# First norm: the first rows of each chunk summed by TensorE in four column tiles

**Profiler page.** One profiled execution on the slowest core, in us unless ns is written; L12 is line 12 of the kernel. 1 busy time (PEld: TensorE's weight loads), 2 busy tenths in 40 slices (PEclk: granted clock), 3 DMA queues, 4 the chain that ended last, 5 costly groups with the idle time before them and its releaser, 6 DMA issues.

```text
span 1296.0 us, 20738 instructions
## 1 busy us (share of the span) xinstructions
PE 1253.4 (97%) x7190; PEld 1105.4 (85%) x7190; DVE 993.6 (77%) x1290; ACT 617.4 (48%) x875; POOL 50.3 (4%) x98
## 2 busy tenths in 40 slices
PE   5899899999999999999999999999999999999997
PEld 5788899998988888888888888888888888888886
DVE  4788799999898889688888797879777766545454
ACT  3335455555556644555444444444444444434342
POOL 0000100031130000000000000000000000000000
PEclk9789899999999999999999999999999999999999
DMA  9999788888798899758777777776666676555553
GB/s 338 387 386 350 274 292 282 275 285 292 244 314 284 296 355 355 263 178 292 243 225 232 241 230 239 238 245 212 191 184 192 194 260 213 194 194 194 195 195 114
DMA packets 155988, 329.44 MB, mean 254 GB/s; under 512 B 11493, under 2 KB 20438, under 8 KB 155026
## 3 DMA queue, kind: packets, MB, share of 16 engines
q1 hardware_dynamic: 152352, 318.49, 74.0%
q0 software_dynamic: 3280, 9.66, 2.2%
q10 hardware_dynamic: 290, 0.44, 0.1%
HBM read 322.77 MB, written 4.19 MB: 252 GB/s over the span
## 4 chain that ended last, share of the span: by engine, by line
PE 86%; DVE 5%; DMA 4%; ACT 2%; issue 2%; SPq 0%; DVEq 0%; ACTq 0%
PE bank L1281 23%; PE bank L1289 12%; PE bank L1346 6%; PE bank L1344 6%; PE bank L1345 6%; PE bank L1026 5%; PE bank L1028 5%; PE bank L1027 5%; PE bank L1013 4%; PE bank L1015 4%; PE bank L1016 4%; DMA pc<-in_w_ada 3%; DVE acc_c L1440 2%; DVE wlo L1428 1%; ACT whi L680 1%
## 5 line engine op out<-in xcount | busy, mean ns | idle before, releaser
L680 ACT ACTIVATE whi<-wraw 128x1024 fp32r<-128x1024 f32 x408 | 425.1, 1059 | 577.5 <-PE bank L1289 229.4
L1428 DVE TENSOR_TENSOR wlo<-wraw,whi 128x1024 fp32r<-128x1024 f32 x404 | 491.4, 1222 | 243.9 <-ACT whi L680 242.6
L1281 PE MATMUL bank<-h,whi 128*128 128x512 f32 x1400 | 334.7, 391 | 1.2 <-DVE h L1694 0.8
L1281 PEld LDWEIGHTS bank<-h,whi 128*128 128x128 f32 x1400 | 257.1, 188 | 51.8 <-issue 1.2
L1289 PEld LDWEIGHTS bank<-h,wlo 128*128 128x128 f32 x1400 | 179.6, 191 | 6.9
L1289 PE MATMUL bank<-h,wlo 128*128 128x256 f32 x1400 | 181.7, 283 | 0.0
L1013 PE MATMUL bank<-h,whi 128*128 128x256 f32 x512 | 149.0, 291 | 4.4 <-DVE h L1453 4.4
L1015 PE MATMUL bank<-h,whi 128*128 128x256 f32 x512 | 146.1, 285 | 0.0
L1016 PE MATMUL bank<-h,wlo 128*128 128x256 f32 x512 | 146.0, 285 | 0.0
L1344 PE MATMUL bank<-whi,act_hi 128*128 128x512 f32 x336 | 130.9, 389 | 0.0
L1346 PE MATMUL bank<-whi,act_lo 128*128 128x512 f32 x336 | 130.7, 389 | 0.0
(11 more groups left out here) (247 smaller groups left out, 1323.9 us busy)
## 6 DMA issues: line engine op xcount, KB each, us to landing
wraw<-in_w_up SPq DMA_DIRECT2D x176, 512.0 KB, 3.8
araw<-in_w_ada SPq DMA_DIRECT2D x128, 512.0 KB, 5.3
wraw<-in_w_in SPq DMA_DIRECT2D x112, 512.0 KB, 4.9
wraw<-in_w_down SPq DMA_DIRECT2D x88, 512.0 KB, 4.1
pc<-in_w_ada SPq DMA_DIRECT2D x48, 512.0 KB, 11.5
wraw<-in_w_out SPq DMA_DIRECT2D x32, 512.0 KB, 6.6
pc<-in_w_ada SPq DMA_DIRECT2D x32, 256.0 KB, 7.0
x<-in_x SPq DMA_DIRECT2D x2, 1024.0 KB, 8.3
```

The lines of the kernel that those rows point to most:

```text
L680: act.activation(whi[:, slot], wraw[:, slot], ACT.Copy).then_inc(s_hi, 1)
L1281: pe.matmul(ps[bank0 + f], whi[:, (ph.unit0 + j) % RING, k, f * P:(f + 1) * P], h[:, kk].rearrange("p a t -> p (a t)"), start=(kk == 0), s ...
L1428: dve.tensor_tensor(wlo[:, slot], wraw[:, slot], whi[:, slot].bitcast(F32), ALU.subtract).then_inc(s_lo, 1)
```

**Old kernel.**

| what | us |
|---|---|
| median of 3 runs | 1296.33 (1296.04 to 1297.83) |
| profiled execution, its own time | 1297.8 |
| its span in the trace | 1296.0 |
| TensorE busy | 1253.4 (97%) |
| VectorE busy | 993.6 (77%) |
| ScalarE busy | 617.4 (48%) |

**Reference program.**

```python
c_act = jax.nn.silu(c)
mod = c_act @ w_ada[l] + b_ada[l]
sh1, sc1, g1, sh2, sc2, g2 = [m[:, None, :] for m in jnp.split(mod, N_MOD, axis=-1)]
h = rms_norm(x, norm1_w[l]) * (1.0 + sc1) + sh1
proj = h @ w_in[l]
...
x = x + g1 * y_mix
h = rms_norm(x, norm2_w[l]) * (1.0 + sc2) + sh2
...
x = x + g2 * ((jax.nn.silu(gate) * up) @ w_down[l])
```

**Change tried.** For the first norm TensorE takes the first 8 rows of the wide chunks and the first 4 of the narrow ones, in batches of four rows. In a batch each row is one product of 512 moving columns: the row's column of silu(c), padded with 31 zero columns to a 128x32 stationary operand, goes to one of four column tiles of the array, so that each tile writes 32 partitions of one PSUM bank. In a wide chunk these products take the shift part alone, and VectorE adds the scale part of rows 0 to 7 and both parts of rows 8 to 15; in a narrow chunk they take both parts, and VectorE adds rows 4 to 15. VectorE's first add of the part that TensorE summed takes the PSUM bank as its second input instead of `acc_c`; it waits for all of TensorE's rows of the chunk. The batches are issued after units 0 and 2 of the chunk before for chunks 1 and 2, after unit 1 for chunk 3 and after unit 0 for chunk 4.

```diff
-PE_TILES = ((2, 5, 8, 11), (2, 5, 8, 11), (2, 7, 12), (3, 7, 11), (3, 7, 11))
-PE_AFTER = ((0, 1, 3, 4), (0, 1, 3), (0, 1, 3), (0, 1, 1))
+ROWS_AFTER = ((0, 2), (0, 2), (1,), (0,))
 SUM_AFTER = (4, 4, 4, 1)
...
+def rows_of_pe(c):
+
+    return 8 if CHUNK[c] == CT else 4
...
+            gp.memset(csil32[:], 0.0).then_inc(s_csil32, 1)
...
+            act.wait_ge(s_csil32, 1)
+            act.activation(csil32[:, :, 0], ps[0][:, 0:16], ACT.Silu).then_inc(s_csil32, 1)
...
-            def first_piece(i):
...
+            def first_rows(c, batch):
+
+                parts = 1 if CHUNK[c] == CT else 2
+                if c >= 2 and batch == 0:
+                    pe.wait_ge(s_redc, c - 1)
+                for r in range(4 * batch, 4 * batch + 4):
+                    i, q = c * KT + r, r % 4 * 32
+                    pe.wait_ge(s_pc[i % PC_RING], (i // PC_RING + 1) * 16)
+                    pe.matmul(ps[6 + c % 2][q:q + 32, :], csil32[:, r, :], pc[:, i % PC_RING, 0:parts, 0:CHUNK[c] * P],
+                              start=(batch == 0), stop=(batch == rows_of_pe(c) // 4 - 1), skip_group_check=True,
+                              tile_position=(0, q)).then_inc(s_pcp, 1)
...
                     last = pe.matmul(ps[6 + c % 2][:, k:k + 1], acc_c[:, c % 2, part, tile * P:(tile + 1) * P], ones[:, 0:1],
-                                     start=False, stop=True, skip_group_check=True)
+                                     start=True, stop=True)
...
-            pe.wait_ge(s_csilu, 1)
-            first_piece(2)
+            pe.wait_ge(s_csil32, 2)
+            first_rows(0, 0)
+            first_rows(0, 1)
...
-            first_piece(5)
-            first_piece(8)
-            first_piece(11)
             chunk_columns(0)
...
-                    for r, at_ in zip(PE_TILES[m + 1], PE_AFTER[m]):
+                    for batch, at_ in enumerate(ROWS_AFTER[m]):
                         if u - U0[m] == at_:
-                            first_piece((m + 1) * KT + r)
+                            first_rows(m + 1, batch)
...
+                def add(parts, rest=None):
+                    a, new = acc_c[:, c % 2, parts, 0:n], pc[:, i % PC_RING, parts, 0:n]
+                    dve.scalar_tensor_tensor(out=a, in0=new, scalar=csilu[:, r:r + 1], in1=a if rest is None else rest,
+                                             op0=ALU.mult, op1=ALU.add).then_inc(s_pcd, 1)
+
+                if r == of_pe:
+                    dve.wait_ge(s_pcp, pe_before((c + 1) * KT))
+                if CHUNK[c] < CT:
+                    add(slice(0, 2), ps[6 + c % 2].rearrange("p (m n) -> p m n", m=2) if r == of_pe else None)
+                elif r == 0:
+                    dve.tensor_scalar(acc_c[:, c % 2, 1:2], pc[:, i % PC_RING, 1:2], csilu[:, r:r + 1], None, ALU.mult).then_inc(s_pcd, 1)
+                elif r < of_pe:
+                    add(slice(1, 2))
+                elif r == of_pe:
+                    add(slice(1, 2))
+                    add(slice(0, 1), ps[6 + c % 2].unsqueeze(1))
+                else:
+                    add(slice(0, 2))
```

More of the change, by code:

```diff
@@ L75, with steps_of_dve, pe_before, dve_before @@
 LOWS_AT = ((2, 4, 8, 11, 15, 15), (2, 4, 8, 11, 15, 15), (2, 4, 8, 11, 15, 15), (5, 10, 15))
-PC_OF_PE = [c * KT + r for c in range(CHUNKS) for r in PE_TILES[c]]
-PC_OF_DVE = [i for i in range(CHUNKS * KT) if i not in PC_OF_PE]
+def rows_of_pe(c):
+    return 8 if CHUNK[c] == CT else 4
+def steps_of_dve(c):
+    return KT + 1 if CHUNK[c] == CT else KT - rows_of_pe(c)
+def pe_before(i):
+    c, r = i // KT, i % KT
+    return sum(rows_of_pe(e) for e in range(c)) + (min(r, rows_of_pe(c)) if r else 0)
+def dve_before(i):
+    c, r = i // KT, i % KT
+    mine = sum(steps_of_dve(e) for e in range(c))
+    if r and CHUNK[c] == CT:
+        return mine + r + (r > rows_of_pe(c))
+    return mine + max(r - rows_of_pe(c), 0) if r else mine
 OUT0, UP0 = PROJ_UNITS, PROJ_UNITS + 32
@@ L240, in build @@
         acc_c = at(Z + 94 * K, "acc_c", [2, 2, CT * P])
+        csil32 = at(Z + 102 * K, "csil32", [KT, 32])
         htmp0 = at(Z + 48 * K, "htmp0", [4, SEQ])
@@ L334, in build @@
         s_pcp = sem("s_pcp")
+        s_csil32 = sem("s_csil32")
         s_pcd = sem("s_pcd")
@@ L491, in load_first @@
                 if i >= PC_RING:
[L492 to L495, removed]
+                    old = i - PC_RING
+                    if old % KT < rows_of_pe(old // KT):
+                        sp.wait_ge(s_pcp, pe_before(old) + 1)
+                    if dve_before(old + 1) > dve_before(old):
+                        sp.wait_ge(s_pcd, dve_before(old + 1))
                 m, row = i // KT, i % KT * P
@@ L962, in _ @@
             pe.transpose(ps[1][:, 0:97], rows[0:97, 0, :], ident[0:97, 0:97]).then_inc(s_prmT, 1)
-            def first_piece(i):
[L966 to L976, removed]
+            def first_rows(c, batch):
[8 more added lines that the diff above has]
+                              tile_position=(0, q)).then_inc(s_pcp, 1)
             def chunk_columns(c):
-                pe.wait_ge(s_pcd, sum(i < (c + 1) * KT for i in PC_OF_DVE))
+                pe.wait_ge(s_pcd, dve_before((c + 1) * KT))
                 for k in range(2 * CHUNK[c]):
@@ L1431, in first_piece @@
                 c, r = i // KT, i % KT
+                n, of_pe = CHUNK[c] * P, rows_of_pe(c)
+                if dve_before(i + 1) == dve_before(i):
+                    return
                 dve.wait_ge(s_pc[i % PC_RING], (i // PC_RING + 1) * 16)
-                a, new = acc_c[:, c % 2, :, 0:CHUNK[c] * P], pc[:, i % PC_RING, :, 0:CHUNK[c] * P]
-                if r == 0:
+                if dve_before(i) == dve_before(c * KT):
                     if c >= 2:
                         dve.wait_ge(s_red, c - 1)
-                    ins = dve.tensor_scalar(a, new, csilu[:, r:r + 1], None, ALU.mult)
                 else:
-                    dve.wait_ge(s_pcd, PC_OF_DVE.index(i))
-                    ins = dve.scalar_tensor_tensor(out=a, in0=new, scalar=csilu[:, r:r + 1], in1=a, op0=ALU.mult, op1=ALU.add)
-                ins.then_inc(s_pcd, 1)
+                    dve.wait_ge(s_pcd, dve_before(i))
+                def add(parts, rest=None):
[15 more added lines that the diff above has]
+                    add(slice(0, 2))
             def chunk(c):
@@ L1463, in _ @@
             for r in range(KT):
-                if r not in PE_TILES[0]:
-                    first_piece(r)
+                first_piece(r)
                 if r == 1:
@@ L1482, in _ @@
                 for r in range(KT):
-                    if r not in PE_TILES[c + 1] and r >= CHUNK[c] // 2:
+                    if r >= CHUNK[c] // 2:
                         first_piece((c + 1) * KT + r)
```

**Estimate beforehand.** Loads bound the stage to about 100 us, VectorE from 104 to 138 us, then TensorE the kernel; chunk losses of 1.5 + 3 + 3 + 4 + 4.5 = 16 us, less 2 us hidden, gave 1310 us, range 1300 to 1324.

**Effect.** The kernel now needs 1.4% more time.

The changed kernel takes 1315.23 us (median of 4 runs, 1314.45 to 1315.32) against 1297.08 us for the kernel before beside it (1296.04 to 1297.9): 18.2 us more, a ratio of 1.0138 with a 95% interval of 1.0126 to 1.015. It is slower, by 1.4%, and the interval leaves no doubt of it.

The account below looks back on a forecast made before the run.

Parts of the forecast that it names:

- What bounds the stage: First 140 us: paced by the first norm's row loads (387 GB/s) to about 100 us, by VectorE from 104 to 138 us.
- TensorE's saving is worth nothing: First norm: TensorE gives up 112 small products, 25.6 us, for 32 of 512 columns, while it sits idle for VectorE's sums.
- The price of a batch: TensorE's four 512-column products: about 1 us if the column tiles run side by side, some 3.5 us if they don't.
- the serial case: TensorE's column tiles don't run side by side: some 10 us more, left to the range.
- VectorE's work per wide chunk: VectorE's adds in a wide chunk go from 12 adds, 15.8 us, to 17.5 us; a narrow chunk saves 0.4 us.
- The loss by chunk: VectorE's first add of both operands waits for TensorE's rows: chunks 0 to 4 lose 1.5, 3, 3, 4 and 4.5 us.
- The term that was wrong: First-norm stage: 2 us taken off the 16 us sum because some of VectorE's waits hide behind the loads.
- The strongest way to the other side: VectorE reaches those adds late anyway, waits cost nothing, TensorE's saving moves every chunk forward: about 1292 us; faster had chance 0.12.

**Why the prediction was right.**

The main cause of the loss of 18 us: VectorE's first add of both operands waits for TensorE's sums, and TensorE, which works in order, reaches the batch that makes them only after one to three units of the present chunk. The changed kernel's trace has four such waits, 14.9 us in all. With VectorE not waiting and TensorE's sums left out of the result, the kernel took 1302.2 us instead of 1315.2; with the last batch of each of chunks 1 to 4 moved one unit forward, and nothing else, 1304.5 us; and the kernel before, with its own sharing of the rows and that order of VectorE's adds put in, went from 1296.8 to 1312.8 us.

Point by point:

- What bounds the stage. Said: the loads to about 100 us, then VectorE up to 138 us with TensorE idle for its sums. The first half is right for the kernel before. The second holds for its chunk 4 alone, where TensorE stood 3.9 us ahead of the sums: from 104 to 122 us TensorE was busy without a gap, beside a VectorE that was busy for 16.4 of 17.9 us. After the change the DMA rate fell from 387 to 360 and then 320 GB/s in the wide chunks, and VectorE had no wait for loaded rows between 50 and 160 us: the chain of VectorE and TensorE had taken over.
- TensorE's saving is worth nothing. Right. Its rows took 15.3 us in place of 27.9 us, and it stood 35.8 us ahead of the column sums in place of 7.4 us. A saving on an engine that waits for another turns into more waiting; the larger part of those 28 us is that VectorE's adds came late.
- The price of a batch: about 1 us side by side, 3.5 us one after the other. It took 1.06 us for four rows at full clock, and in chunk 0, where the rows come in one by one, a single row took 1.04 us; so the column tiles run side by side. The Trainium skill, "TensorEngine Tiling (Array Packing)", Key Properties, says that "Tiles operate independently"; the trace agrees, with 1.04 us for one and 1.06 us for four. The price was reckoned from 0.29 us for a product of 128 columns, which would make the serial case 4.6 us and not 3.5; such products took 0.23 us in the changed kernel. Nothing hangs on it, since the serial case didn't occur.
- VectorE's work per wide chunk, 15.8 to 17.5 us, and no gain there. Right in kind: its busy time over the whole kernel went up by 1.2 us though the change was to unload it. Half adds cost more than half: 0.75 us for 512 columns against 1.28 us for 1,024. The 15.8 us are those of 12 operations; chunk 2 had 13 before the change and so gained one less. The first operation of a chunk was a product without a second tensor, 0.75 us for all 1,024 columns, as short as one half add. The Trainium skill, "VectorE: DVE Perf Modes", Mode 2×_2P, has it that `tensor_scalar` of fp32 gets twice the rate and `tensor_tensor` doesn't; the trace agrees, for the add with two tensors used here: from 512 to 1,024 columns the product grows from 0.48 to 0.75 us and the add from 0.75 to 1.28 us, 0.27 against 0.53 us. So in the wide chunks splitting that first operation lost a cheap one.
- The loss by chunk. Said 1.5, 3, 3, 4 and 4.5 us. By the times at which the factors of the chunks come it was 2.0, 4.0, 3.4, 4.7 and 4.3 us, 18.5 us. The mechanism is right, and each size within 1 us. In part that is luck, for inside the chunks the moments were less exact. TensorE's rows of chunk 1 were to be summed at about 56 us and VectorE went on at 59.4 us, 2 us of which are the late chunk 0; the wait in chunk 3 was to be 5 us and was 2.9 us, because VectorE stood 2.0 us for ScalarE first. The loss of chunk 0 is apart from the waits: no batch is waited for there. With chunk 0 alone shared out as before, its factors came 2.1 us earlier, those of chunk 4 1.1 us, and the kernel took 1313.7 us.
- The term that was wrong: 2 us taken off because some waits would hide behind the loads. VectorE's own waits for loads did go, 3.3 us between 50 and 160 us, but the losses by chunk were already sized net of them, as sums that come 3 us later. So they were taken off twice. Without it the sum is 16 us; the losses of chunks 0 to 3 were sized 2.6 us too small together and that of chunk 4 0.2 us too large, which makes the 18.5 us.
- The strongest way to the other side, that VectorE reaches those adds late anyway and TensorE's time moves the chunks forward, fell on the first half: it reached them 2.9 to 4.9 us early. The 1292 us named for it had no working. In the kernel without the wait the second half fell as well: TensorE's saved time was there, and the kernel still took 1302.2 us, 5.4 us over the one before.

What is left without the wait is explained in part. With chunk 0 as before as well, the kernel took 1300.2 us, 3 us over the one before beside it, and its factors came later by 1.5 us up to chunk 2, 1.4 us more in chunk 3 and 0.5 us in chunk 4. For the 1.4 us in chunk 3 a reason is only argued from the traces: the kernel before did one product and two adds before the first low part of that chunk, where VectorE waits for ScalarE in any case, and waited only 0.5 us; in the new sharing VectorE has no row to add there, and stands 2.0 us. No run put those adds back alone. The rest stays open. A rival for part of it is TensorE's clock: in this kernel too TensorE stood longer ahead of the column sums of chunk 1, and they took 3.57 us, against 2.90 us before.

**What to carry to other kernels.**

When part of a sum is moved to another engine, what counts is when the partial sum must be ready. Taken up as the first operand it must be there early; the engine that makes it then has to reach it in its own order, so place it ahead of long units, or take it up at the end as the kernel before did. The first of these was run here and brought 1315.2 us down to 1304.5 us, still 7.6 us over the kernel before; the second wasn't tried with the column tiles. And look at which rows get cheaper: here the shorter adds fell where VectorE waited for loads and saved nothing, and seven full adds in a row before the result put chunk 0 off by 2 us.

**What the runs showed of the hardware.**

A product of a 128x32 stationary operand with 512 f32 columns took 1.04 us by itself, and four of them in four column tiles took 1.06 us together (1.04 us each in chunk 0 and 1.06 us a batch in chunks 1 to 4, at granted clock 1.00 where it was read). Products of 128 f32 columns through the full array took 0.23 us each (32 in 7.4 us, granted clock 1.00). Per column that is 2.0 ns for one tile, 0.52 ns for four side by side and 1.8 ns for the full array. The weight load of such a tile took 0.11 us against 0.19 us for 128 columns, in the median.

TensorE's granted clock fell where it waited: the mean of the stretch of chunk 4, in which it stood 9.3 us ahead of the column sums, is 0.73, and it is 0.91 in the kernel before. That is a mean of stretches at the full 2.4 GHz and at 1.2 GHz. What the low level costs shows in the column sums of chunk 1: behind a wait of 7.4 us, at a clock of 0.50, they took 3.57 us; in the kernel before, at a mean of 0.63, 2.90 us. With VectorE's wait taken away, the stretch of chunk 4 shows 0.92 again, but those of chunks 1 to 3 show 0.80, 0.84 and 0.89, against 0.85, 0.91 and 0.94 in the kernel before. So the cost of the lower clock lies in part within the 13 us of that run and in part in what was left, and wasn't measured apart.
